# A Strassen feed-forward trunk: from two pairs of chunks in a looped body to three pairs written out, with half a down product behind each pair

## Chip, cores and metric

One Trainium2 (trn2) chip, one of its cores. The metric is device time of one execution in microseconds, the median of the runs. All times in the trace are microseconds from the start of the span.

## The reference

Two layers of x: (1, 256, 1024) in float32. Each layer is a feed-forward half step, a mixing stage, and a second feed-forward half step; a final RMS norm follows.

```python
def swiglu(h, w_gate, w_up, w_down):
    return (jax.nn.silu(h @ w_gate) * (h @ w_up)) @ w_down
...
    for l in range(DEPTH):
        x = x + 0.5 * swiglu(rms_norm(x, ffn1_norm[l]), ffn1_w_gate[l], ffn1_w_up[l], ffn1_w_down[l])
        h = rms_norm(x, mix_norm[l])
        z = h @ w_in[l]
...
        x = x + jnp.concatenate([a, m], axis=-1) @ w_out[l]
        x = x + 0.5 * swiglu(rms_norm(x, ffn2_norm[l]), ffn2_w_gate[l], ffn2_w_up[l], ffn2_w_down[l])
    return rms_norm(x, final_norm)
```

D_MODEL is 1024, D_FF is 2816. a is neighbourhood attention of 8 heads, m a multi-scale pooling; the change does not touch their arithmetic.

## The kernel before

**Tiles.** The 256 tokens are two tiles t of 128. D_FF is cut into 11 chunks of 256 columns. A weight unit is a tile of 128 x 2048 float32 (1 MB): half the contraction of a chunk's gate and up weights side by side (names a and b: rows 0 to 511 and 512 to 1023), or all the down weights of a chunk (d). For precision each operand is split into a high and a low part: ScalarE writes w_hi as a copy of w_raw (`split_hi`, L627; with the norm's gains L634), VectorE writes w_lo = w_raw - w_hi (`split_lo`, L984 and L995), both in two halves; and TensorE makes three products of each pair of tiles: hi by hi (L1397), hi by lo (L1398), lo by hi (L1400). A block is four 128-row pieces of a contraction, so 12 matmuls of 512 columns.

**An ordinary chunk.** `ordinary` (L1573) projects a chunk for one t with the whole contraction, 24 matmuls into bank t of PSUM. ScalarE makes the silu (L712), VectorE the gate (L1045) into `gated`. TensorE transposes the 128x256 result for both t in four transposes into bank 6 (L1506); ScalarE stores gt_hi (L701), VectorE gt_lo (L1051). `whole_down` (L1578) then multiplies by the chunk's down unit into banks 2 to 5, 12 matmuls for each t.

**A pair of chunks in Strassen's scheme.** Two chunks X and Y are projected together: the 2x2 blocks are the token tile, the half of the contraction, and the chunk. Seven block products (`seventh`, L1492) replace eight. Their weight operands are four loaded blocks B11, B12, B21, B22 and four sums made in place: T1 = B11 + B12, T2 = T1 + B22, T4 = B21 + T2 by VectorE (`add_units`, L1131, counted by `sum_ready`), and T3 by a DMA of GpSimd that accumulates onto B12 (`weight_sums`, L509, issued at L506, counted by `t3_loaded`). The activations' operands are A11, A12, A21, A22 and S1 to S4 in `xs_hi` and `xs_lo`. The order of products is B11 (bank 7), T1 (bank 0), B21 (7), B22 (0), T2 (bank 1), T3 (1), T4 (7); each counts up `m_ready`. ScalarE copies the first two results out (`copy_m`, L746), VectorE makes seven combinations (L1135, counted by `combined`) called c11, u, m5, p1, u, m5, u, then the gates of the pair (L1139) into `gated_x` and `gated`. T3's product overwrites bank 1, so TensorE waits for `combined` 7n+2, the first u.

**Slots and order.** There are five slots for w_raw, w_hi and w_lo: 0 to 2, and e and f, which exist in the feed-forward stages only (their memory overlaps that of the mix stage). In a stage a and b are the two slots of the gate and up units and d that of the down unit. All order is written out by hand, engine by engine: SyncE's queue in `load_ff` (L390), ScalarE's and VectorE's in their `ff_body` and `ff_stage` (L753, L796, L1121, L1199), TensorE's in L1586 and L1630. A unit may be split into a slot once the last products from it are done (`g0_used`, `gu_ready`, `down_used`, `m_ready`), and loaded once the unit before it has been split.

A stage has chunks 0, 1 and 2 in ordinary form, and a loop of two bodies. A body holds an ordinary chunk, a pair, a second ordinary chunk read from slots e and f, and four down products. The eleventh chunk is ordinary; its transposes are made for each t apart. The body on TensorE, from the fourth product on:

```python
                seventh(layer, ff, BANK_Z, b, 3 * j + 3, S4)
                seventh(layer, ff, BANK_Y, e, 3 * j + 1, S2)
                whole_down(layer, ff, i, d, 3 * j + 2)
                pe.wait_ge(combined, 7 * n + 2)
                seventh(layer, ff, BANK_Y, f, 3 * j + 1, S3)
                pe.wait_ge(combined, 7 * n + 1)
                seventh(layer, ff, BANK_X, a, 3 * j + 4, A22)
...
                ordinary(layer, ff, 2 * j + 3, 0, (e, f), units)
```

Of the kernel before, what the change touches and what calls it, by code (L numbers as in the profile page):

```python
# [24 lines left out]
D_MODEL = 1024  # L25
SEQ = 256
DEPTH = 2
# [25 lines left out]
SLOT_E, SLOT_F = 3, 4  # L53
BODIES = 2
N_ORDINARY = 3 + 2 * BODIES
# [18 lines left out]
def slot_counts(first, second, down, e, f):  # L74
# [3 lines left out]
    for stage in (FF1, None, FF2):  # L78
# [4 lines left out]
        else:  # L83
# [7 lines left out]

UNITS_BEFORE, UNITS_PER_LAYER = slot_counts(4 + 3 * BODIES, 3 + 3 * BODIES, 2 + 3 * BODIES,
                                            3 * BODIES, 3 * BODIES)
RAWS_BEFORE, RAWS_PER_LAYER = slot_counts(4 + 2 * BODIES, 3 + 3 * BODIES, 2 + 3 * BODIES,
                                          2 * BODIES, 2 * BODIES)

# [7 lines left out]
def trunk(nc, x, ffn1_norm, ffn1_w_gate, ffn1_w_up, ffn1_w_down, mix_norm, w_in, rpb, w_pool,  # L104
# [8 lines left out]
    with ctx:  # L113
# [8 lines left out]
        w_raw = [sb(f"w_raw{s}", [P, UNIT]) for s in range(SLOT_E)]  # L122
        w_hi = [sb(f"w_hi{s}", [P, UNIT], F32R) for s in range(SLOT_E)]
        w_lo = [sb(f"w_lo{s}", [P, UNIT], F32R) for s in range(SLOT_E)]
# [13 lines left out]
        with ExitStack() as feed_forward:  # L138
            def sb_ff(name, shape, dt=F32):
                return feed_forward.enter_context(nc.sbuf_tensor(name, shape, dt))  # L140

            xs_lo = sb_ff("xs_lo", [P, N_OPERANDS, 4, P], F32R)
            w_raw += [sb_ff("w_raw_e", [P, UNIT]), sb_ff("w_raw_f", [P, UNIT])]
            for s in ("e", "f"):
                w_hi.append(sb_ff(f"w_hi_{s}", [P, UNIT], F32R))
                w_lo.append(sb_ff(f"w_lo_{s}", [P, UNIT], F32R))
# [6 lines left out]
        final_gain = sb("final_gain", [P, D_MODEL])  # L153
# [166 lines left out]
        def pair_no(layer, ff, j):  # L320

            return ff_no(layer, ff) * BODIES + j

# [12 lines left out]
        def gt_no(layer, ff, i):  # L336

            return layer * (2 * (N_FF_CHUNKS + 1)) + ((ff["stage"] // 2) * (N_FF_CHUNKS + 1) + i)
# [9 lines left out]
        def _(sp):  # L348
# [41 lines left out]
            def load_ff(layer, ff, weights, begun=0):  # L390
                a, b = ff["g"]
                d, e, f = ff["d"], SLOT_E, SLOT_F

                def free(slot, k):
                    wait_raw_free(slot, unit_no(layer, ff["stage"], slot, k))

                for i in range(begun, 3):
                    for h, slot in enumerate((a, b)):
                        free(slot, i)
                        load_gate_up(layer, weights, i, h, slot)  # L400
                    if i == 1:
                        free(d, 0)
                        load_down(layer, weights, 0, d)

                sp.wait_ge(gu_ready[0], ord_no(layer, ff, 0) + 1)
                with sp.Fori(0, BODIES) as j:
                    i = 4 * j + 2
                    n = pair_no(layer, ff, j)
                    free(d, 3 * j + 1)
                    load_gate_up(layer, weights, i + 2, 0, e)  # L410
                    free(b, 3 * j + 2)
                    load_down(layer, weights, i - 1, d)
                    free(f, 3 * j)
                    load_gate_up(layer, weights, i + 1, 0, f)
                    free(a, 3 * j + 3)
                    load_gate_up(layer, weights, i + 2, 1, a)
                    free(b, 3 * j + 3)
                    load_gate_up(layer, weights, i + 1, 1, b)
                    free(d, 3 * j + 2)
                    load_down(layer, weights, i, d)  # L420
                    sp.wait_ge(sum_ready, 3 * n + 2)
                    load_gate_up(layer, weights, i + 3, 0, b)
                    free(f, 3 * j + 2)
                    load_gate_up(layer, weights, i + 3, 1, f)
                    free(d, 3 * j + 3)
                    load_down(layer, weights, i + 1, d)
                    sp.wait_ge(sum_ready, 3 * n + 3)
                    load_down(layer, weights, i + 2, e)
                    free(a, 3 * j + 5)
                    load_gate_up(layer, weights, i + 4, 0, a)  # L430
                    free(e, 3 * j + 3)
                    load_gate_up(layer, weights, i + 4, 1, b)
                free(b, 3 * BODIES + 2)
                load_down(layer, weights, LAST - 1, d)
                free(a, 3 * BODIES + 3)
                load_down(layer, weights, LAST, a)
# [40 lines left out]
        def _(pool):  # L477
# [31 lines left out]
            def weight_sums(layer, ff, weights, j):  # L509

                f = SLOT_F
                pool.wait_ge(sum_ready, 3 * pair_no(layer, ff, j) + 1)
                pool.wait_ge(raw_ready[f], raw_count(f, raw_no(layer, ff["stage"], f, 2 * j)))
                add_load(layer, weights, 4 * j + 3, 1, f, t3_loaded)
# [11 lines left out]
            def load_bias(layer):  # L526
                pool.wait_ge(gu_ready[1], ord_no(layer, FF1, 2 * BODIES + 1) + 1)
# [12 lines left out]
            for j in range(BODIES):  # L540
# [6 lines left out]
            for j in range(BODIES):  # L547
# [3 lines left out]
            for j in range(BODIES):  # L551
# [4 lines left out]
            for j in range(BODIES):  # L556
# [23 lines left out]
        def _(act):  # L580
# [13 lines left out]
            def load_params(layer):  # L594
                act.dma_start(w_pool_sb[:, :, :], w_pool[layer, :, :, :].rearrange("g c d -> c g d")
# [6 lines left out]
            def load_tables(layer):  # L602
                if layer == 0:
                    act.dma_start(mask[:, :], col_mask).then_inc(mask_loaded, 16)
# [1289 lines left out]
```

## Time and profile before

| | us |
|---|---|
| median of 3 runs | 915.77 |
| lowest and highest | 915.73, 916.33 |
| the profiled execution | 916.29 |
| its span, first to last instruction | 914.5 |
| TensorE busy in the span | 905.3 |
| VectorE busy | 704.0 |
| ScalarE busy | 539.3 |

Engines are named PE (TensorE), DVE (VectorE), ACT (ScalarE), POOL (GpSimd) and SP (SyncE). A matmul lasts longer than the distance to the next start, because matmuls are pipelined; the same holds to a smaller degree on DVE and ACT. In a timeline, instructions of the same line and tiles that follow without a gap are one row (x2).

### The profile page before, as it was taken

The page shows a single profiled execution, that of the slowest core. Times are in us where ns is not written, and L with a number is a line of the kernel's source. Part 1 is how long each engine was busy: PE and PEld are TensorE (multiplying, and loading weights), DVE is VectorE, ACT ScalarE, POOL GpSimd, SP SyncE. Part 2 cuts the span into 40 slices and gives each one's busy share as a digit, 9 for nine tenths or more (in the row PEclk, how much of TensorE's full clock was granted, in tenths as well). Part 3 has the DMA queues.
Part 4 walks back from the last instruction along what each step waited for, and adds up shares of the span by engine and source line. Part 5 has one row for each costly group of instructions (what it writes and reads, how often), then busy time and mean ns, then how long its engine had stood idle before and what let it go on. Part 6 is the DMA issues. An engine that isn't in the chain of part 4 may idle for free.

```text
span 914.5 us, 12693 instructions
## 1 busy us (share of the span) xinstructions
PE 905.3 (99%) x4217; PEld 741.0 (81%) x4217; DVE 704.0 (77%) x946; ACT 539.3 (59%) x793; POOL 47.1 (5%) x78
## 2 busy tenths in 40 slices
PE   8999999999999999999999999999999999999997
PEld 6788888887878888888888888888877888888886
DVE  5999599459757998597489986975787588968954
ACT  6775366457638566465385655644675496555633
POOL 1010010010001010100010101010100001001000
PEclk9999999999999999999999999999999999999999
DMA  7966747755245857675267676676434277675831
GB/s 244 347 170 233 275 92 278 240 176 186 93 126 166 307 116 277 213 216 211 92 227 280 141 278 199 207 235 232 138 141 145 84 265 230 218 273 118 274 116 47
DMA packets 131101, 180.76 MB, mean 198 GB/s; under 512 B 7664, under 2 KB 107296, under 8 KB 131056
## 3 DMA queue, kind: packets, MB, share of 16 engines
q1 hardware_dynamic: 117744, 165.43, 52.4%
q0 software_dynamic: 9984, 11.22, 7.4%
q10 hardware_dynamic: 3328, 3.54, 1.2%
q8 instruction: 25, 0.41, 0.2%
q14 instruction: 20, 0.16, 0.0%
HBM read 179.11 MB, written 2.07 MB: 198 GB/s over the span
## 4 chain that ended last, share of the span: by engine, by line
PE 94%; DMA 2%; DVE 2%; ACT 1%; SPq 1%; issue 1%; POOLq 0%; DVEq 0%; POOL 0%; ACTq 0%
PE ps L1397 28%; PE ps L1400 28%; PE ps L1398 28%; PE ps L1506 2%; DMA w_raw<-in_ffn_w_up_dram 1%; PE ps L1458 1%; PE ps L1407 1%; PE ps L1408 1%; PE ps L1480 1%; PE ps L1696 1%; PE ps L1712 1%; PE ps L1724 1%; PE ps L1740 1%; DMA w_raw_f<-in_ffn_w_up_dram 1%; SPq L376 0%
## 5 line engine op out<-in xcount | busy, mean ns | idle before, releaser
L984 DVE TENSOR_TENSOR w_lo<-w_raw,w_hi 128x1024 fp32r<-128x1024 f32 x184 | 216.5, 1218 | 86.4 <-ACT w_hi L627 85.9
L627 ACT ACTIVATE w_hi<-w_raw 128x1024 fp32r<-128x1024 f32 x168 | 167.2, 1049 | 91.0 <-PE ps L1400 91.0
L1397 PE MATMUL ps<-w_hi,gt_hi 128*128 128x512 f32 (+1 forms) x356 | 138.8, 390 | 0.0
L1398 PE MATMUL ps<-w_lo,gt_hi 128*128 128x512 f32 (+1 forms) x356 | 137.7, 387 | 0.0
L1397 PE MATMUL ps<-w_hi,xs_hi 128*128 128x512 f32 x288 | 114.0, 396 | 0.0
L1400 PE MATMUL ps<-w_hi,xs_lo 128*128 128x512 f32 x288 | 112.4, 390 | 0.0
L1398 PE MATMUL ps<-w_lo,xs_hi 128*128 128x512 f32 x288 | 112.2, 390 | 0.0
L1397 PE MATMUL ps<-w_hi,xt_hi 128*128 128x512 f32 x272 | 110.0, 404 | 1.0 <-DVE xt_lo L1009 0.8
L1400 PE MATMUL ps<-w_hi,gt_lo 128*128 128x512 f32 (+1 forms) x356 | 109.8, 387 | 0.0
L1398 PE MATMUL ps<-w_lo,xt_hi 128*128 128x512 f32 x272 | 106.1, 390 | 0.0
L1400 PE MATMUL ps<-w_hi,xt_lo 128*128 128x512 f32 x272 | 101.0, 391 | 0.0
L995 DVE SCALAR_TENSOR_TENSOR w_lo<-w_raw,gains,w_hi 128x512 fp32r<-128x512 f32 x128 | 88.0, 746 | 16.9 <-ACT w_hi L634 13.3
L634 ACT ACTIVATE w_hi<-w_raw,gains 128x512 fp32r<-128x512 f32 x120 | 76.6, 714 | 5.1 <-PE ps L1400 4.7
L1400 PEld LDWEIGHTS ps<-w_hi,gt_lo 128*128 128x128 f32 x356 | 66.9, 188 | 13.7
L1397 PEld LDWEIGHTS ps<-w_hi,gt_hi 128*128 128x128 f32 x356 | 66.9, 188 | 13.6 <-DVE gt_lo L1051 0.4
L1398 PEld LDWEIGHTS ps<-w_lo,gt_hi 128*128 128x128 f32 x356 | 66.9, 188 | 13.2
L1400 PEld LDWEIGHTS ps<-w_hi,xs_lo 128*128 128x128 f32 x288 | 54.0, 188 | 11.5
L1397 PEld LDWEIGHTS ps<-w_hi,xt_hi 128*128 128x128 f32 x272 | 51.1, 188 | 14.9 <-issue 3.0
L1398 PEld LDWEIGHTS ps<-w_lo,xs_hi 128*128 128x128 f32 x288 | 54.2, 188 | 10.7
L1397 PEld LDWEIGHTS ps<-w_hi,xs_hi 128*128 128x128 f32 x288 | 54.1, 188 | 10.6
L1400 PEld LDWEIGHTS ps<-w_hi,xt_lo 128*128 128x128 f32 x272 | 51.0, 188 | 11.1
L1398 PEld LDWEIGHTS ps<-w_lo,xt_hi 128*128 128x128 f32 x272 | 51.2, 188 | 8.9
(151 smaller groups left out, 1487.9 us busy)
## 6 DMA issues: line engine op xcount, KB each, us to landing
w_raw<-in_ffn_w_down_dram SPq DMA_DIRECT2D x72, 512.0 KB, 5.4
w_raw<-in_ffn_w_gate_dram SPq DMA_DIRECT2D x62, 512.0 KB, 4.6
w_raw<-in_ffn_w_up_dram SPq DMA_DIRECT2D x62, 512.0 KB, 5.7
w_raw<-in_w_in_dram SPq DMA_DIRECT2D x32, 512.0 KB, 4.7
w_raw_f<-in_ffn_w_gate_dram SPq DMA_DIRECT2D x16, 512.0 KB, 5.3
w_raw_f<-in_ffn_w_up_dram SPq DMA_DIRECT2D x16, 512.0 KB, 6.2
w_raw_e<-in_ffn_w_down_dram SPq DMA_DIRECT2D x16, 512.0 KB, 7.0
w_raw<-in_w_out_dram SPq DMA_DIRECT2D x16, 512.0 KB, 5.2
```

The costliest lines, as they stand in the source:

```text
L627: nc.scalar.activation(w_hi[slot][:, part], w_raw[raw][:, part], ACT.Copy).then_inc(hi_ready[slot], 2)
L634: nc.scalar.activation(w_hi[slot][:, part], w_raw[raw][:, part], ACT.Copy, scale=g).then_inc(hi_ready[slot], 1)
L984: nc.vector.tensor_tensor(w_lo[slot][:, part], w_raw[raw][:, part], w_hi[slot][:, part].bitcast(F32), ALU.subtract).then_inc(lo_ready[slot ...
L995: nc.vector.scalar_tensor_tensor(w_lo[slot][:, part], w_raw[slot][:, part], g, w_hi[slot][:, part].bitcast(F32), ALU.mult, ALU.subtract).t ...
L1397: nc.tensor.matmul(o, hi, wh, start=start, stop=False)
L1398: nc.tensor.matmul(o, hi, wl, start=False, stop=False)
L1400: last = nc.tensor.matmul(o, lo, wh, start=False, stop=bool(stop))
L1407: nc.tensor.matmul(out, hi, w_hi_part, start=start, stop=False)
L1408: nc.tensor.matmul(out, hi, w_lo_part, start=False, stop=False)
L1458: last = nc.tensor.matmul(ps[:, bank, :], xt_lo[:, 0, 4 * a + k, :], w_hi[slot][:, k * BANK:(k + 1) * BANK], start=False, stop=(a, k) == ( ...
L1480: last = nc.tensor.transpose(xt_bank(t, h)[:, k * P:(k + 1) * P], resid[:, t, c:c + P], ident[:, :])
L1506: last = nc.tensor.transpose(ps[:, 6, (k * TT + t) * P:(k * TT + t + 1) * P], source[:, t, k * P:(k + 1) * P], ident[:, :])
```

## The change

Each stage runs chunks 0, 1 and 2 in ordinary form, then pair 0 (chunks 3, 4), ordinary 5, pair 1 (6, 7), ordinary 8, pair 2 (9, 10). The loops are unrolled. Names of units ("5a", "B21.1", "T3.0", "d9") with two tables say which slot a unit is split into and which raw slot it is loaded into; slots e and f change places in memory. In a pair, only the t = 0 half of the ordinary chunk's down product stands between T2 and T3; the t = 1 half follows T4. In the last pair the transposes of X stand in the middle of this second half, the transposes of Y behind it. VectorE makes the sum T4 before c11, and T1's sum and split before the pair starts. The final gain is loaded into a raw slot late in the last stage; `pool_m` is loaded behind the second mix unit's split on ScalarE instead of in the feed-forward stage; GpSimd's bias loads wait for the sixth product of the last pair.

```diff
-BODIES = 2
-N_ORDINARY = 3 + 2 * BODIES
+PAIRS = 3
+N_ORDINARY = 2 + PAIRS
...
+SPLITS = dict(a=("0a", "1a", "B21.0", "T4.0", "B21.1", "T4.1", "B21.2", "T4.2", "d10"),
+              b=("0b", "1b", "B22.0", "d3", "B22.1", "d6", "B22.2"),
+              d=("d0", "d1", "d2", "d4", "d5", "d7", "d8"),
+              e=("2a", "B11.0", "T2.0", "5a", "B11.1", "T2.1", "8a", "B11.2", "T2.2", "d9"),
+              f=("2b", "T1.0", "T3.0", "5b", "T1.1", "T3.1", "8b", "T1.2", "T3.2"))
...
 SyncE, load_ff, behind the first pair's loads
+                summed(0, 2)
+                gate_up("5a", 5, 0)
+                split("d2")
+                gate_up("5b", 5, 1)
+                summed(0, 3)
+                down(3)
+                split("T3.0")
+                down(4)
+                split("T4.0")
+                gate_up("B11.1", 7, 0)
+                split("5a")
+                gate_up("B12.1", 6, 0)
+                split("5b")
+                gate_up("B21.1", 7, 1)
+                split("d3")
+                gate_up("B22.1", 6, 1)
+                split("d4")
+                down(5)
...
 ScalarE, ff_stage, ahead of the first pair
+                unit("B21.0", (g0_used, ord_no(layer, ff, 1) + 1))
+                silu_of(layer, ff, 2, 0)
+                unit("B11.0", (g0_used, ord_no(layer, ff, 2) + 1))
+                silu_of(layer, ff, 2, 1)
+                unit("B22.0")
+                split_sum(layer, ff, "T1", 0, (sum_ready, 3 * n + 1),
+                          (gu_ready[1], ord_no(layer, ff, 2) + 1))
+                unit("d2", (down_used, down_no(layer, ff, 3)))
...
 ScalarE, last_pair
+                pair_begun(layer, ff, j)
+                split_unit(layer, ff, f"d{x}", (m_ready, 7 * n + 5))
+                act.wait_ge(combined, 7 * n + 4)
+                silu_pair(p1, 0, 1)
...
+                silu_pair(m5, 1, 0)
+                act.wait_ge(combined, 7 * n + 7)
+                silu_pair(u, 1, 1)
+                store_gt_hi(layer, ff, x, 1)
+                split_unit(layer, ff, f"d{y}", (m_ready, 7 * n + 7))
+                store_gt_hi(layer, ff, y)
...
 VectorE, ff_stage, ahead of the first pair
+                gate(layer, ff, 2, 0)
+                unit(layer, ff, "B11.0")
+                first_sum(layer, ff, 0)
+                gate(layer, ff, 2, 1)
+                unit(layer, ff, "B21.0")
+                unit(layer, ff, "T1.0")
+                unit(layer, ff, "B22.0")
...
 VectorE, pair_begun
+                add_units(layer, ff, f"B11.{j}", f"B22.{j}")
+                unit(layer, ff, f"d{o}")
+                unit(layer, ff, f"T2.{j}")
+                store_gt_lo(layer, ff, o)
+                dve.wait_ge(sum_ready, 3 * n + 2)
+                split_done(layer, ff, f"B21.{j}")
+                add_units(layer, ff, f"B21.{j}", f"B11.{j}")
                 dve.wait_ge(m_copied, 2 * n + 1)
                 dve.wait_ge(m_ready, 7 * n + 3)
                 combine(c11, ps[:, BANK_X, :], p1, ALU.add)
+                unit(layer, ff, f"T3.{j}")
                 gate_pair(c11, gated, 0, 0, 4 * n + 1)
                 dve.wait_ge(m_ready, 7 * n + 5)
                 combine(u, ps[:, BANK_Y, :], p1, ALU.add)
...
+                unit(layer, ff, f"T4.{j}")
                 gate_pair(p1, gated_x, 0, 1, 4 * n + 2)
...
 VectorE, last_pair
+                split_lo(slot, m, raw=raw, halves=(0,))
+                second_column(n)
+                gate_pair(m5, gated_x, 1, 0, 4 * n + 3)
+                last_block(n)
+                split_lo(slot, m, raw=raw, halves=(1,))
+                gate_pair(u, gated, 1, 1, 4 * n + 4)
+                store_gt_lo(layer, ff, x, 1)
+                unit(layer, ff, f"d{y}")
+                store_gt_lo(layer, ff, y)
...
 TensorE, pair
+                seventh(layer, ff, BANK_Y, f"T2.{j}", S2)
+                whole_down(layer, ff, o, ts=(0,))
                 pe.wait_ge(combined, 7 * n + 2)
+                seventh(layer, ff, BANK_Y, f"T3.{j}", S3)
                 pe.wait_ge(combined, 7 * n + 1)
+                seventh(layer, ff, BANK_X, f"T4.{j}", A22)
...
 TensorE, ff_stage
+                ordinary(layer, ff, 2, 0, 2, {4: lambda: transpose_gated(layer, ff, 1)})
+                ordinary(layer, ff, 2, 1, 2)
+                whole_down(layer, ff, 1)
+                pair(layer, ff, 0)
+                for j in range(1, PAIRS):
+                    x, y, o = 3 * j, 3 * j + 1, 3 * j + 2
+                    n = pair_no(layer, ff, j - 1)
+                    whole_down(layer, ff, o - 3, ts=(1,))
+                    pe.wait_ge(combined, 7 * n + 4)
+                    ordinary(layer, ff, j + 2, 0, o)
+                    transpose_x(layer, ff, j - 1)
+                    pe.wait_ge(combined, 7 * n + 6)
+                    ordinary(layer, ff, j + 2, 1, o, {4: lambda: transpose_y(layer, ff, j - 1)})
+                    whole_down(layer, ff, x, buf=1)
+                    whole_down(layer, ff, y)
+                    pair(layer, ff, j)
+
+                x, y = LAST - 1, LAST
+                whole_down(layer, ff, LAST - 2, ts=(1,),
+                           after={(1, 0): lambda: transpose_x(layer, ff, PAIRS - 1)})
+                transpose_y(layer, ff, PAIRS - 1)
```

## Rows read from the trace of the kernel before

**Rows 1.** The page: busy time of each engine, granted clock in 40 slices, the chain.
```profile
PE 905.3 (99%) x4217; PEld 741.0 (81%) x4217; DVE 704.0 (77%) x946; ACT 539.3 (59%) x793; POOL 47.1 (5%) x78
...
PEclk9999999999999999999999999999999999999999
...
PE 94%; DMA 2%; DVE 2%; ACT 1%; SPq 1%; issue 1%; POOLq 0%; DVEq 0%; POOL 0%; ACTq 0%
```
**Rows 2.** Groups: line, engine, operation, count | busy us, mean ns | idle before.
```profile
L984 DVE TENSOR_TENSOR w_lo<-w_raw,w_hi 128x1024 fp32r<-128x1024 f32 x184 | 216.5, 1218 | 86.4 <-ACT w_hi L627 85.9
L627 ACT ACTIVATE w_hi<-w_raw 128x1024 fp32r<-128x1024 f32 x168 | 167.2, 1049 | 91.0 <-PE ps L1400 91.0
```
**Rows 3.** Timeline of TensorE at T3's product, first pair: start, duration, instruction.
```profile
343.45 0.39 PE L1397 MATMUL ps<-w_hi_f,xs_hi 128*128 128x512 f32 x1
343.67 0.39 PE L1398 MATMUL ps<-w_lo_f,xs_hi 128*128 128x512 f32 x1
```
**Rows 4.** Timeline of TensorE around a set of transposes.
```profile
312.56 0.60 PE L1506 MATMUL ps<-ident,gated 128*128 128x128 f32 x4
...
313.23 0.39 PE L1398 MATMUL ps<-w_lo,xs_hi 128*128 128x512 f32 x1
```
**Rows 5.** Timeline of VectorE in the first pair of the second feed-forward stage.
```profile
326.95 2.35 DVE L984 TENSOR_TENSOR w_lo<-w_raw,w_hi 128x1024 fp32r<-128x1024 f32 x2
329.22 2.28 DVE L1131 TENSOR_TENSOR w_raw_e<-w_raw_e,w_raw 128x2048 f32<-128x2048 f32 x1
331.42 2.35 DVE L984 TENSOR_TENSOR w_lo<-w_raw,w_hi 128x1024 fp32r<-128x1024 f32 x2
...
335.96 0.68 DVE L1051 TENSOR_TENSOR gt_lo<-ps,gt_hi 128x512 fp32r<-128x512 f32 x1
336.56 0.68 DVE L1135 TENSOR_TENSOR normed<-ps,normed 128x512 f32<-128x512 f32 x1
337.16 2.35 DVE L984 TENSOR_TENSOR w_lo_f<-w_raw_f,w_hi_f 128x1024 fp32r<-128x1024 f32 x2
339.43 0.48 DVE L1139 SCALAR_TENSOR_TENSOR gated<-normed,rstd_scaled,silu 128x256 f32<-128x256 f32 x1
339.82 2.28 DVE L1131 TENSOR_TENSOR w_raw<-w_raw,w_raw_e 128x2048 f32<-128x2048 f32 x1
342.02 0.68 DVE L1135 TENSOR_TENSOR normed<-ps,normed 128x512 f32<-128x512 f32 x1
342.74 0.69 DVE L1135 TENSOR_TENSOR normed<-normed 128x512 f32<-128x512 f32 x1
```
**Rows 6.** Timeline of TensorE in the ordinary chunk of slots e and f.
```profile
351.38 0.39 PE L1400 MATMUL ps<-w_hi_e,xs_lo 128*128 128x512 f32 x1
351.75 0.50 PE L1397 MATMUL ps<-w_hi_f,xs_hi 128*128 128x512 f32 x1
```
**Rows 7.** Timeline of ScalarE in the same pair as rows 5.
```profile
329.56 0.60 ACT L746 ACTIVATE normed<-ps 128x512 f32<-128x512 f32 x1 [0.18 <-PE ps L1400]
...
337.27 0.51 ACT L750 ACTIVATE silu<-normed,rstd 128x256 f32<-128x256 f32 x1 [1.30 <-DVE normed L1135]
```
**Rows 8.** Timeline of TensorE: start of chunk 2 and of the pair.
```profile
307.12 0.39 PE L1397 MATMUL ps<-w_hi,xs_hi 128*128 128x512 f32 x1
...
323.91 0.39 PE L1397 MATMUL ps<-w_hi_e,xs_hi 128*128 128x512 f32 x1
```
**Rows 9.** DMAs: three of the page's issues (KB, us to landing); L506 alone.
```profile
w_raw<-in_ffn_w_up_dram SPq DMA_DIRECT2D x62, 512.0 KB, 5.7
w_raw<-in_w_in_dram SPq DMA_DIRECT2D x32, 512.0 KB, 4.7
pool_m<-in_pool_matrix_dram ACTq DMA_DIRECT2D x2, 1024.0 KB, 7.6
...
DMA to landing us min/median/max: 6.1/7.2/9.9
```
**Rows 10.** Timeline of TensorE at the start of the kernel.
```profile
1.47 2.93 PE L1833 MATMUL ps<-zeros 128*128 128x512 f32 x6 [1.47 <-DVE zeros L972]
```

More of the change, by code:

```diff
@@ L390, in load_ff, with into @@
             def load_ff(layer, ff, weights, begun=0):
[L391 to L400, printed above, removed]
+                def into(unit):
+                    return raw_of(layer, ff, unit)[0]
@@ new lines, in split, with summed, gate_up, down @@
+                def split(unit):
+                    slot, n = split_of(layer, ff, unit)
+                    sp.wait_ge(lo_ready[slot], 4 * n + 5)
+                def summed(j, count):
+                    sp.wait_ge(sum_ready, 3 * pair_no(layer, ff, j) + count)
+                def gate_up(unit, chunk, half):
+                    load_gate_up(layer, weights, chunk, half, into(unit))
+                def down(chunk):
+                    load_down(layer, weights, chunk, into(f"d{chunk}"))
+                for i in range(begun, 2):
+                    for h in range(2):
+                        if i == 0:
+                            wait_raw_free(*first_unit(layer, ff, h))
+                        else:
+                            split("0" + "ab"[h])
+                        gate_up(f"{i}" + "ab"[h], i, h)
@@ L433, in load_ff @@
[L433 to L436, printed above, removed]
+                gate_up("2a", 2, 0)
+                gate_up("2b", 2, 1)
+                split("d0")
+                down(1)
+                split("1a")
+                gate_up("B11.0", 4, 0)
+                split("1b")
+                gate_up("B12.0", 3, 0)
+                split("2a")
+                gate_up("B21.0", 4, 1)
@@ L438, in load_mix @@
+                split("8a")
+                gate_up("B12.2", 9, 0)
+                split("8b")
+                gate_up("B21.2", 10, 1)
+                split("d6")
+                gate_up("B22.2", 9, 1)
+                split("d7")
+                down(8)
+                summed(2, 2)
+                down(9)
+                split("d8")
+                down(10)
+                split("T4.2")
             def load_mix(layer):
@@ L550, in _ @@
             rstd_of(3)
-            for j in range(BODIES):
+            for j in range(PAIRS):
                 weight_sums(1, FF1, first, j)
@@ L1571, in first_gate_up, with ordinary @@
                     last.then_inc(gu_ready[t], 1)
-            def ordinary(layer, ff, i, t, slots, units, before={}, scaled=True):
+            def ordinary(layer, ff, i, t, chunk, before={}, scaled=True):
                 pe.wait_ge(gated_ready[t], ord_no(layer, ff, i))
-                gate_up(layer, ff, t, slots, units, before, scaled).then_inc(gu_ready[t], 1)
-            def whole_down(layer, ff, i, slot, k, first=False, buf=0):
-                n = unit_no(layer, ff["stage"], slot, k)
-                for t in range(TT):
+                gate_up(layer, ff, t, chunk, before, scaled).then_inc(gu_ready[t], 1)
```

457 lines of the change are left out of this document (212 added, 245 removed).

## The prediction

> **What bounds the kernel now.** I read the page first: TensorE is busy for 905.3 of 914.5 us at the full granted clock, and is 94% of the chain that ended last [rows 1]. So the time is a count of matmuls, unless somebody makes TensorE wait. The groups by form come next: VectorE's `w_lo` subtractions (a unit is two of them) are by far its largest group [rows 2]. The timeline of TensorE then gives the real price of a matmul: starts follow each other after 0.227 us (343.45, 343.67; 512 columns), not after the 0.39 that one lasts [rows 3]. Twelve make a block: 2.72 us. A set of four transposes costs 0.45 (312.56 to 313.23 less one matmul) [rows 4]. Last I read VectorE's timeline through a pair. It is gapless from 326.95 on, and what matters there is the step from start to start: a unit's `w_lo` 2.27, a weight sum 2.20, a gate 0.39, a `gt_lo` 0.60, a combination 0.60, or 0.72 where the next one reads it [rows 5]. ScalarE's half unit lasts 1.05 [rows 2]. For a handover between two other engines I allow 0.1; `c11` to silu took 0.03 (337.24 to 337.27), a product to ScalarE 0.2 [rows 5, 7].
>
> **What is removed.** In a stage there were 2 pairs and 7 ordinary chunks; now there are 3 and 5. A pair takes 7 blocks where two ordinary chunks take 8, so each of the four stages loses one block, 12 matmuls: 48 x 0.227 = 10.9 us off a TensorE that has no slack. Down products and transposes stay as many. The ordinary chunk that read slots e and f goes as well, and with it a small wait in the middle of its first half (351.38 to 351.75, and 0.50 instead of 0.39 for the matmul after it: 0.25 us) [rows 6]; four of the kind make 1.0. Together 11.9 us.
>
> **What VectorE gets.** A body now has 12 unit splits, 3 sums, 7 combinations, 6 gates and 3 `gt_lo`: 27.2 + 6.6 + 4.5 + 2.4 + 1.8 = 42.5 us. TensorE's body has 17 blocks of 12 and three sets of transposes: 46.3 + 1.4 = 47.7. VectorE fits, with 5 us to spare, but the order is fixed, so each pair has to be walked. I count from the start of B11's product. B11, T1, transposes, B21, B22, T2, half a down product: T3's product is due at 6 x 2.72 + 0.45 = 16.8. It needs bank Y, so it waits for the combination of `u` (`combined` 7n+2).
>
> *Later pairs (8 of 12).* T1's product ends at 5.44, ScalarE's copy of `m5` starts 0.2 later (in the profile 329.56, behind a product that began at 323.91 + 2.72) and takes 0.6; the first half of T2's `w_hi` takes 1.05, and `w_lo` starts 0.1 behind it, at 7.4 [rows 2, 7, 8]. Then 2.27 + 0.60 + 2.20 (the sum into B21) + 0.60 + 2.27 (T3) + 0.39, and `u` ends at 16.4. It is in time by 0.4 us. After it VectorE has waits of its own (1.8 us before `gt_lo` of the first pair chunk), so nothing piles up. Cost: none, hidden by half a down product; if the 0.4 is not there, each tenth more costs 0.8 us over the eight.
>
> *First pair of a stage (4 of 12).* Here the cover is too thin. I place it in the second feed-forward stage of the profile, where chunk 2 starts at 307.12 and the pair at 323.91 [rows 8]. B11 is split into slot e, which chunk 2 has just used, so its `w_hi` waits for `g0_used` at 307.12 + 3 x 2.72 + 0.45 = 315.7. ScalarE 0.2 later, a first half of 1.05, 0.1: `w_lo` of B11 at 317.1. From there VectorE is full: B11 2.27, sum 2.20, gate 0.39, B21, T1, B22 6.81 and 0.1 of small waits reach 328.9. What follows (sum, `d`, T2, `gt_lo`, `c11`, T3, gate, sum, `u`) are the instructions that lasted from 329.22 to the end of `u` at 342.70 [rows 5], so 13.5 us again, whatever their order: 342.4. T3's product is due at 323.91 + 16.8 = 340.7; the old one began at 343.45 only because a whole down product stood ahead of it [rows 3]. TensorE waits 1.7, plus 0.1 and the 0.11 by which the first matmul after a wait is longer [rows 6]: 1.85 us (1.7 to 1.9 by the rounding) in each stage, 7.4 in all. VectorE is level again by the first pair chunk's `gt_lo`.
>
> *Last pair, end of a stage (4).* Nothing ordinary stands behind it now. The last product ends at 22.3 and only half a down product (2.72) and the transposes of X (0.45) cover the rest. VectorE: `u` from 15.7, the two other combinations to 17.8, T4 to 20.0, gate, half of `d9` to 21.6, two combinations to 22.8, ScalarE's silu 0.1 + 0.51 [rows 7], gate 23.9 (which holds the transposes of X by 0.4), last combination 24.5, the other half 25.6, gate 26.0, `gt_lo` of X 26.7. The transposes of Y were due at 22.3 + 2.72 + 0.45 = 25.4: 1.3 us each, 5.2 in all. Next in line is `gt_lo` of Y, at 29.7 against 29.9 for the down product that reads it; that is hidden by X's down product.
>
> **Loads and queues.** A body asks SyncE for 10 units in 47.7 us instead of 13 in 60.6, the same rate. The tightest is B21 of the next pair: issued when the split of the ordinary chunk's second unit ends (26.1), wanted by ScalarE at 31.9, while such a load lands 5.7 us after its issue [rows 9]; ScalarE has 2 us to give before VectorE asks for it. In the queue d1 now stands ahead of B11 and B12, which are wanted 10 us later. The accumulating DMA of GpSimd is issued a third time; its slowest landed after 9.9 us [rows 9], and T3 asks for it 12 us or more after the sum. GpSimd's bias loads wait for the last pair's sixth product, which ends 19 us before the stage does, and are read only in the mix stage, behind the splits of its units 2 and 3. `pool_m` (1 MB, 7.6 us to land [rows 9]) moves behind mix unit 2 on ScalarE's queue and is read after six of the eight column projections; it costs between nothing and 2.9 us in each layer (its landing less the 4.7 of a mix weight [rows 9]); I take nothing, since the mix weights are asked for ahead of their splits. All at nothing. The bodies are also no longer loops: TensorE's sequencer has no share in the chain that ended last [rows 1], so there is nothing to win. The Trainium skill ("Advanced Engine Details and Errata", Control Flow Timing) gives about 108 ns for a compare-and-branch; by that figure eight iterations would be at most an estimated 0.9 us, and no row shows any of it on the path.
>
> **Sum.** -11.9 + 7.4 + 5.2 = +0.7 us. The profiled execution (span 914.5, 916.29 with what lies around it) becomes a span of 915.2 and 917.0; the median of the runs shown lies 0.5 lower, so 916.5. A measurement of this kernel can tell about 0.2% (1.8 us) from no change. My terms rest on chains of some 20 steps; I take 1.3 to 2.3 for the first pair and 0.9 to 1.8 for the end, so -3.1 to +4.5: 912.7 to 920.3.
>
> **Rivals.**
> - **The first pair doesn't wait** (faster; 0.15): if `u` were ready by 340.7, only the end would pay: -11.9 + 5.2, 909 us. For it: the old first pair made it by 0.7 us. Against: these 0.7 came from 2.72 us more of down products, and VectorE has no gap from 317.1 on. If neither place paid, 904 (0.05).
> - **The thin cover of the later pairs fails** (slower; 0.2): the place is the same wait for `combined` 7n+2, and it decides as soon as copy, split or silu are 0.4 us later than in rows 5 and 7, as by a `d` split of ScalarE in front of the copy. With 0.6 us in each of eight: +4.8, 921.3 us. For it: 0.4 out of 16.8 is little. Against: the same steps ran here without gaps.
> - **The clock falls in the new pauses** (0.03): the first six matmuls, at the lower of the two levels, took 2.93 us, 0.49 each [rows 10]; twelve such behind each 1.85 us pause add 4 x 12 x 0.26 = 12.6: 929 us. The granted clock is full in every slice today [rows 1], with no pause of this length to judge by. The Trainium skill ("TensorE: Matmul & The Clock Gate", HAM oscillation) says that waits between matmul groups can send the array back to half rate.
> - **It doesn't do what it says**: that no block goes away is excluded by the count, 84 instead of 96 matmuls.
>
> **Chances.** Forecast 0.57, whose range lies mostly within 0.2% of 915.8 but spills over on both sides. Faster 0.24 (0.20 of the rivals, 0.04 of the spill), same 0.44, slower 0.32. The range, 911 to 921, takes in the terms' bounds and the near parts of the first two rivals.
>
> **What would show it.** 4 fewer matmuls of `w_lo` with `xs` in a stage; T3's product behind VectorE's `u` once a stage with some 1.8 us of idle TensorE, and not in later pairs; the transposes of Y behind `gt_lo` about 1.3 us; VectorE near 775 us busy (3 units, 3 sums and 7 combinations more a stage); clock still full. I am wrong if T3 starts without a pause in the first pair, if it pauses in the others, or if a `w_hi` waits for a load.

## The result, and the profile after

Twenty runs of each kernel: 917.37 us (916.56 to 918.98) against 915.96 (915.54 to 916.40) before. The ratio is 1.0016, with a 95% interval of 1.0009 to 1.0023, so the change is no gain; at most it loses a quarter of a per cent. The forecast was 916.5 us, in a range from 911 to 921. The profiled execution of after took 918.16 us, its span is 916.5 (914.5 before, 915.2 forecast).

The page comes first: busy times, granted clock and chain, and two groups (count | busy us, mean ns | idle before and who ended it).

```profile
PE 897.2 (98%) x4169; PEld 731.7 (80%) x4169; DVE 773.5 (84%) x1006; ACT 570.7 (62%) x821; POOL 57.4 (6%) x86
...
PEclk9999999999999999999999999999999999999999
...
PE 78%; DVE 12%; issue 4%; DMA 2%; ACT 2%; SPq 1%; DVEq 0%; POOLq 0%; ACTq 0%; POOL 0%
...
L1080 DVE TENSOR_TENSOR w_lo<-w_raw,w_hi 128x1024 fp32r<-128x1024 f32 x104 | 122.0, 1218 | 18.4 <-ACT w_hi L703 17.9
...
L1516 PE MATMUL ps<-w_hi_f,xs_hi 128*128 128x512 f32 x192 | 76.3, 398 | 7.0 <-DVE normed L1233 7.0
```

Against [rows 1] the page shows three things. 48 matmuls are gone (4217 to 4169). VectorE works 69.5 us more (704.0 to 773.5; 775 was forecast). And the chain that ended last runs over VectorE for 12% of the span, where it was 2%: TensorE now has somebody to wait for. Who, the list of TensorE's waits tells (us in total, times, longest). Of its rows these are the ones that the kernel before doesn't have:

```profile
PE ps L1516 <- DVE normed L1233: 7.0, 4, 1.8
PE ps L1625 <- DVE gt_lo L1147: 3.1, 4, 0.8
...
PE ps L1625 <- DVE gated_x L1237: 0.7, 4, 0.2
PE ps L1599 <- DVE resid L1100: 0.2, 1, 0.2
```

Three waits, four times each, once a stage: at T3's product, at the transposes of Y, at the transposes of X. The fourth row is a single one. A matmul's end lies later than the next could start, so idle time is shorter than what a wait costs. The cost is read from start to start. In the first pair of the second stage, TensorE:

```profile
340.24 0.61 PE L1519 MATMUL ps<-w_hi,gt_lo 128*128 128x512 f32 x2
342.59 0.50 PE L1516 MATMUL ps<-w_hi_f,xs_hi 128*128 128x512 f32 x1 [1.73 <-DVE normed L1233]
342.92 0.39 PE L1517 MATMUL ps<-w_lo_f,xs_hi 128*128 128x512 f32 x1
```

The second of the two matmuls at 340.24 begins 0.227 later, at 340.47, so T3's was due at 340.69; it began at 342.59. That is 1.90 us, within 0.03 the same in all four stages. The matmul after it starts 0.33 later and not 0.227, which adds 0.11: 2.01 us in all, where the forecast, with the same 0.11 in it, had 1.85. VectorE's timeline says why the start is late:

```profile
317.16 2.36 DVE L1080 TENSOR_TENSOR w_lo_e<-w_raw,w_hi_e 128x1024 fp32r<-128x1024 f32 x2 [1.45 <-ACT w_hi_e L703]
319.63 2.29 DVE L1216 TENSOR_TENSOR w_raw<-w_raw 128x2048 f32<-128x2048 f32 x1
...
329.04 2.28 DVE L1216 TENSOR_TENSOR w_raw<-w_raw,w_raw_f 128x2048 f32<-128x2048 f32 x1
...
341.45 0.48 DVE L1237 SCALAR_TENSOR_TENSOR gated<-normed,rstd_scaled,silu 128x256 f32<-128x256 f32 x1
341.85 0.68 DVE L1233 TENSOR_TENSOR normed<-ps,normed 128x512 f32<-128x512 f32 x1
```

It waits for the copy into slot e until 317.16 and from there has no gap up to `u`, which ends at 342.53 (forecast: 317.1 and 342.4). In the second pair, by contrast, `u` is in time, here VectorE's row and TensorE's:

```profile
389.26 0.68 DVE L1233 TENSOR_TENSOR normed<-ps,normed 128x512 f32<-128x512 f32 x1
```
```profile
390.42 0.39 PE L1516 MATMUL ps<-w_hi_f,xs_hi 128*128 128x512 f32 x1
```

`u` ends at 389.94 and T3's product starts at 390.42 with no idle time noted. At the end of the stage, TensorE and then VectorE:

```profile
445.26 0.66 PE L1625 MATMUL ps<-ident,gated_x 128*128 128x128 f32 x4 [0.18 <-DVE gated_x L1237]
...
446.68 0.62 PE L1519 MATMUL ps<-w_hi,gt_lo 128*128 128x512 f32 x2
448.08 0.63 PE L1625 MATMUL ps<-ident,gated 128*128 128x128 f32 x4 [0.78 <-DVE gt_lo L1147]
```
```profile
444.72 0.48 DVE L1237 SCALAR_TENSOR_TENSOR gated_x<-normed,rstd_scaled,silu 128x256 f32<-128x256 f32 x1 [0.58 <-ACT silu L820]
445.12 0.69 DVE L1233 TENSOR_TENSOR normed<-ps,normed 128x512 f32<-128x512 f32 x1
445.72 1.22 DVE L1080 TENSOR_TENSOR w_lo_e<-w_raw_e,w_hi_e 128x1024 fp32r<-128x1024 f32 x1
446.86 0.48 DVE L1237 SCALAR_TENSOR_TENSOR gated<-normed,rstd_scaled,silu 128x256 f32<-128x256 f32 x1
447.25 0.68 DVE L1147 TENSOR_TENSOR gt_lo<-ps,gt_hi 128x512 fp32r<-128x512 f32 x1
```

X's transposes were due 0.227 after 444.69, the start of the matmul ahead of them: 0.34 late. Y's were due at 447.14: 0.94 late. Together 1.28 (forecast 1.3), without what the first instructions after a wait take longer.

One thing was not forecast. In layer 1 ScalarE waits 3.58 us for the first weights of the mix stage, and behind that the transposes of the residual begin 0.33 late. ScalarE, then TensorE:

```profile
634.82 2.56 ACT L710 ACTIVATE w_hi<-w_raw,gains 128x512 fp32r<-128x512 f32 x4 [3.58 <-DMA w_raw<-in_w_in_dram]
```
```profile
638.97 1.26 PE L1599 MATMUL ps<-ident,resid 128*128 128x128 f32 x8 [0.17 <-DVE resid L1100]
```

### The profile page after: what moved, and what is told of

Read it like the earlier page. It is cut to its first block, busy times and chain, and to the rows that moved or that the text cites. A ratio compares the mean times of both kernels' runs of the same rounds, so it can differ in the third digit from the quotient of the medians.

```text
span 916.5 us, 11513 instructions
## 1 busy us (share of the span) xinstructions
PE 897.2 (98%) x4169; PEld 731.7 (80%) x4169; DVE 773.5 (84%) x1006; ACT 570.7 (62%) x821; POOL 57.4 (6%) x86
## 4 chain that ended last, share of the span: by engine, by line
PE 78%; DVE 12%; issue 4%; DMA 2%; ACT 2%; SPq 1%; DVEq 0%; POOLq 0%; ACTq 0%; POOL 0%
PE ps L1516 23%; PE ps L1519 23%; PE ps L1517 23%; DVE w_lo_f L1080 3%; DVE normed L1233 2%; PE ps L1625 2%; DVE w_lo L1080 2%; DVE w_lo_e L1080 2%; DMA w_raw<-in_w_in_dram 1%; DMA w_raw<-in_ffn_w_up_dram 1%; PE ps L1526 1%; PE ps L1577 1%; PE ps L1527 1%; DVE w_raw_e L1216 1%; PE ps L1599 1%
## 5 line engine op out<-in xcount | busy, mean ns | idle before, releaser
L1080 DVE TENSOR_TENSOR w_lo<-w_raw,w_hi 128x1024 fp32r<-128x1024 f32 x104 | 122.0, 1218 | 18.4 <-ACT w_hi L703 17.9
L1516 PE MATMUL ps<-w_hi,gt_hi 128*128 128x512 f32 (+1 forms) x322 | 125.6, 390 | 0.0
L703 ACT ACTIVATE w_hi<-w_raw 128x1024 fp32r<-128x1024 f32 x88 | 88.2, 1051 | 59.1 <-PE ps L1519 56.4
L1516 PE MATMUL ps<-w_hi_f,xs_hi 128*128 128x512 f32 x192 | 76.3, 398 | 7.0 <-DVE normed L1233 7.0
L820 ACT ACTIVATE silu<-normed,rstd 128x256 f32<-128x256 f32 x48 | 24.5, 511 | 88.4 <-DVE normed L1233 88.4
L1516 PE MATMUL ps<-w_hi_e,xs_hi 128*128 128x512 f32 x192 | 75.5, 393 | 0.0
L1519 PE MATMUL ps<-w_hi_f,xs_lo 128*128 128x512 f32 x192 | 75.0, 391 | 0.0
L1519 PE MATMUL ps<-w_hi_e,xs_lo 128*128 128x512 f32 x192 | 74.8, 390 | 0.0
L1517 PE MATMUL ps<-w_lo_f,xs_hi 128*128 128x512 f32 x192 | 74.8, 390 | 0.0
L1517 PE MATMUL ps<-w_lo_e,xs_hi 128*128 128x512 f32 x192 | 74.7, 389 | 0.0
```

The lines of the kernel that those rows point to most:

```text
L703: nc.scalar.activation(w_hi[slot][:, part], w_raw[raw][:, part], ACT.Copy).then_inc(hi_ready[slot], 2)
L820: nc.scalar.activation(silu[:, s, :], source[:, 0:FC], ACT.Silu, scale=rstd[:, t, :]).then_inc(pair_silu, 1)
L1080: nc.vector.tensor_tensor(w_lo[slot][:, part], w_raw[raw][:, part], w_hi[slot][:, part].bitcast(F32), ALU.subtract).then_inc(lo_ready[slot ...
L1516: nc.tensor.matmul(o, hi, wh, start=start, stop=False)
L1517: nc.tensor.matmul(o, hi, wl, start=False, stop=False)
L1519: last = nc.tensor.matmul(o, lo, wh, start=False, stop=bool(stop))
```

## The experiments

The theory on trial is the forecast's sum: TensorE's saved blocks are given back in two places, in each stage 1.90 us in the first pair and 1.28 at the end, both behind VectorE's fixed order. Its rivals: something else sets the time at these places, so that mending them brings nothing; or the rest lies in the clock or in the loads. All kernels are edits of the changed one, so "gain" is against 917.37.

| kernel | us (lowest to highest) | ratio to before, 95% |
|---|---|---|
| whole down product in the first pair | 908.84 (908.5 to 909.87) | 0.9928 (0.9911 to 0.9944) |
| B21's split earlier | 912.05 (911.76 to 912.89) | 0.9962 (0.9947 to 0.9976) |
| second pair bare | 928.75 (928.20 to 929.99) | 1.0144 (1.0127 to 1.0161) |
| other order at the stage's end | 915.44 (914.9 to 917.84) | 1.0000 (0.9991 to 1.0010) |
| bias loads later | 917.21 (916.26 to 918.80) | 1.0016 (1.0007 to 1.0025) |
| first and fourth | 906.91 (906.61 to 907.58) | 0.9904 (0.9888 to 0.9919) |
| first, fourth and fifth | 906.37 (906.13 to 906.59) | 0.9896 (0.9881 to 0.9911) |
| whole down product in the last pair | 925.50 (925.36 to 927.05) | 1.0104 (1.0089 to 1.0119) |

**The whole down product ahead of T3, in the first pair alone.**

```diff
-                whole_down(layer, ff, o, ts=(0,))
+                whole_down(layer, ff, o, ts=(0, 1) if j == 0 else (0,))
...
-                    whole_down(layer, ff, o - 3, ts=(1,))
+                    if j > 1:
+                        whole_down(layer, ff, o - 3, ts=(1,))
```

> Edit: in the first pair of each stage the whole down product of chunk 2 stands ahead of T3's product, as in the kernel before; pairs 1 and 2 keep the half. Theory (in the first pair VectorE brings u 1.7 us too late for the thin cover, so TensorE idles 1.9 us once a stage): the due time moves 2.72 us back, the wait for u is gone, 4 x 1.9 = 7.6 us less than the changed kernel's 917.4, so 909.8 us; ratio to the kernel before 0.993. The old body had 0.7 us of margin at this place and the new one would have 0.8. Rival (the wait is only moved, since the second half no longer stands behind T4 and VectorE is late for the ordinary chunk that follows): the same 917 us, with a wait at chunk 5's first matmul or at its slot.

908.84 us, a gain of 8.5 from moving twelve matmuls a stage ahead of two products. The list of TensorE's waits has lost its first row; what is left of the new ones:

```profile
PE ps L1625 <- DVE gt_lo L1147: 3.1, 4, 0.8
...
PE ps L1625 <- DVE gated_x L1237: 0.7, 4, 0.2
```

The cover is what decides: 2.72 us more of it remove the pause. The second stage, measured as in the table at the end of this section, is 2.02 us shorter (173.53 for 175.55), which is the 1.90 and the 0.11; four times that is 8.1 of the 8.5. The rest is within what single executions differ by.

**VectorE splits B21 ahead of chunk 2's gate and of B11.** It has 1.45 us of idle time there.

```diff
 VectorE, ff_stage
+                unit(layer, ff, "B21.0")
                 gate(layer, ff, 2, 0)
                 unit(layer, ff, "B11.0")
...
-                unit(layer, ff, "B21.0")
```

> Edit: only the order of VectorE ahead of the first pair: the split of B21.0 (a slot that is free early) is made before the gate of chunk 2 and the split of B11.0, in time in which VectorE waits for ScalarE. Half down product as in the changed kernel. Theory (u is late because VectorE has no gap from B11.0's split on; the 2.2 us it idled just before are the missing time): u comes about 2.1 us earlier, the wait falls from 1.9 us to 0 or a few tenths, 7 to 7.6 us less than 917.4, so 910 to 910.5 us. Rival (u is held by something else than VectorE's own queue, such as the accumulating load or ScalarE's T2 and T3 copies): unchanged, 917 us, and VectorE shows an idle time between B11.0's split and u.

912.05 us: 5.3 of the 7 to 7.6 expected. The pause fell to between 0.57 and 0.74, not to nothing. VectorE's timeline shows where the earlier start went:

```profile
321.43 2.36 DVE L1080 TENSOR_TENSOR w_lo_f<-w_raw,w_hi_f 128x1024 fp32r<-128x1024 f32 x2 [0.85 <-ACT w_hi_f L719]
```

It comes to T1 sooner, and there waits 0.85 us for ScalarE (the copy of T1 into slot f), whose order was left as it was. So the cause is VectorE's chain, as in the theory, and what is late next is ScalarE.

**The later pairs: the second one without any down product ahead of T3.** This tests the 0.4 us by which the others make it.

```diff
-                whole_down(layer, ff, o, ts=(0,))
+                if j != 1:
+                    whole_down(layer, ff, o, ts=(0,))
...
-                    whole_down(layer, ff, o - 3, ts=(1,))
+                    whole_down(layer, ff, o - 3, ts=(0, 1) if j == 2 else (1,))
```

> Edit: in pair 1 of each stage the whole down product stands behind T4 and nothing stands ahead of T3's product. Theory (in the later pairs the half down product covers the wait for u with some 0.4 us of margin): the cover of 2.72 us gone leaves a wait of about 2.3 us plus 0.2 of restart in four places, 9 to 10 us more than 917.4, so about 927 us. Rival (the later pairs have ample margin since VectorE has 5 us to spare in a body): a wait well under 1 us in each, 917 to 920 us.

928.75 us, 11.4 more. Of 2.72 us of cover taken away 2.28 came back as a pause, in each stage, so 0.44 had been margin: the thin margin of the forecast, measured. 4 x 2.28 is 9.1, with the longer first matmul 9.6. The profiled span grew by 10.9, and what shows behind one of these pauses accounts for the rest:

```profile
392.15 0.50 PE L1516 MATMUL ps<-w_hi_f,xs_hi 128*128 128x512 f32 x1 [2.13 <-DVE normed L1233]
...
393.73 0.63 PE L1516 MATMUL ps<-w_hi_f,xs_hi 128*128 128x512 f32 x1
394.16 0.63 PE L1517 MATMUL ps<-w_lo_f,xs_hi 128*128 128x512 f32 x1
394.59 0.63 PE L1519 MATMUL ps<-w_hi_f,xs_lo 128*128 128x512 f32 x1
```

From 393.73 on seven matmuls follow each other after 0.43 us, not 0.227. The granted clock of 393.6 to 396.7 is 0.50: it fell to its lower level, 1.2 GHz, though only once in four. From the start of T3's product to that of the fifteenth matmul it took 4.91 us, behind the pause of the first pair 3.32, so this fall cost 1.6 us. That had not been expected, and later kernels look for it.

**The end of the stage: `second_column` ahead of the first half of d9's split.**

```diff
 VectorE, last_pair
+                second_column(n)
                 split_lo(slot, m, raw=raw, halves=(0,))
-                second_column(n)
```

> Edit: in the last pair VectorE makes the first half of d9's split after the two combinations of the second column instead of before them, so that it falls into the time in which ScalarE makes the silu. Theory (the end of a stage waits for VectorE's serial chain of combination, silu, gate, gt_lo): the transposes of X no longer wait (0.35 us) and those of Y wait 0.6 instead of 0.95 us or less; 4 x 0.65 = 2.6 us less than 917.4, about 914.8 us. Rival (the end waits for the last product's result and ScalarE, not for VectorE's queue): no change, 917.4 us.

915.44 us, 1.9 less instead of 2.6. X's wait is gone and Y's is 0.66 instead of 0.94, which makes 0.62 in each stage, 2.5 in four. In layer 1 the next one in line took some of it back, the residual's transposes, which wait longer than before:

```profile
637.12 0.55 PE L1599 MATMUL ps<-ident,resid 128*128 128x128 f32 x3 [0.48 <-DVE resid L1100]
```

**Bias loads behind the stage.** In layer 1 GpSimd's bias loads start at 623.2, in the same microsecond as SyncE's loads for the first mix units. Here they wait for the last chunks' down products.

```diff
-                pool.wait_ge(m_ready, 7 * pair_no(layer, FF1, PAIRS - 1) + 6)
+                pool.wait_ge(down_used, down_no(layer, FF1, LAST + 1))
```

> Edit: GpSimd's four bias loads wait for the down product of chunk 9 at the end of the stage instead of the sixth product of the last pair, 13 us later. Theory (in the changed kernel they go out at the same moment as SyncE's first mix weights, 623.2 and 623.3, which then land after 11 us instead of 5; ScalarE waits 3.6 us for them and the transposes of the residual 0.33): the mix weights land after 5 to 6 us, ScalarE waits for nothing there, and the time falls by 0.3 to 0.8 us, to 916.6 to 917.1; the bias is still read in time. Rival (the mix weights are slow because two units are asked for together, whatever GpSimd does): landing stays at 11 us and so does the time, 917.4.

The mechanism is as expected. The DMA issues between 622 and 640 us (KB each, median us to landing), after and then this kernel:

```profile
w_raw<-in_w_in_dram SPq DMA_DIRECT2D x8, 512.0 KB, 7.0
q_t<-bias_scratch POOLq DMA_DIRECT2D x2, 219.0 KB, 6.4
k_t<-bias_scratch POOLq DMA_DIRECT2D x2, 219.0 KB, 8.8
```
```profile
w_raw<-in_w_in_dram SPq DMA_DIRECT2D x8, 512.0 KB, 5.7
```

ScalarE's wait fell from 3.58 to 0.16 us:

```profile
632.64 2.57 ACT L710 ACTIVATE w_hi<-w_raw,gains 128x512 fp32r<-128x512 f32 x4 [0.16 <-DMA w_raw<-in_w_in_dram]
```

The time didn't follow: 917.21 against 917.37, less than the runs differ among each other. Whether this edit gains anything by itself stays open. Its profiled execution was disturbed by the clock once more, this time behind a pause that the changed kernel has too, the first one at T3. The stretch from 72 to 80 us of after, then of this kernel (length, busy time of PE, PEld, DVE, ACT and POOL with their counts, granted clock, DMA share, GB/s):

```profile
72.00:80.00 8.00, 6.27 (x28) 4.83 (x27) 7.86 (x11) 6.01 (x7) 0.00 (x0) 1.00 0.77 265
```
```profile
72.00:80.00 8.00, 6.24 (x21) 4.67 (x20) 7.86 (x10) 5.03 (x7) 0.00 (x0) 0.79 0.74 269
```

Seven matmuls fewer in the same 8 us, at a mean clock of 0.79. From T3's start to the transposes of the next residual this execution took 115.78 us and the changed kernel 114.16, so the fall cost 1.6 us. It is probably not the only one: the three slowest of this kernel's eleven executions (918.63, the profiled one, 918.78 and 918.80) have a mean granted clock of 0.997, the eight others 0.998 or more.

**First and fourth together, then with the bias loads later.**

> Edit: whole down product ahead of T3 in the first pairs, and the last pair's VectorE order of the run before (first half of d9's split after the second column); bias loads where the changed kernel has them. Theory (the two waits are in different stretches and add up): 908.8 - 1.9 = 906.9 us. Rival (each was measured against the same hidden second limit): 908 us or more.

> Edit: all three, whole down product in the first pairs, VectorE's order in the last pair, bias loads 13 us later. Theory: with the bias loads out of the way the 0.64 us that the transposes of the residual waited in the run with the new order alone is gone too, so 1 us better than that pair of edits alone: 905.5 to 906.2 us, 1.1% faster than the kernel before. Rival (the residual's transposes wait for VectorE's queue and not for the weights): no better than without the bias edit, about 907 us.

906.91 and 906.37 us. The first is as expected, so the two edits add up. The second is 0.2 above what was expected, and 0.54 below the first where 1 was expected, with ranges that just don't overlap (906.61 to 907.58, 906.13 to 906.59; four executions each): so the bias loads are worth about half a microsecond, once the pauses are shorter. The traces put it at the right place: FF1 and mix of layer 1, measured as in the table below, take 260.0 us in the first and 259.2 in the second. This is the best version, 1.0% under the kernel before. Of the new waits one is left:

```profile
PE ps L1625 <- DVE gt_lo L1147: 2.0, 4, 0.5
```

**The whole down product ahead of T3, in the last pair instead.** It takes the cover from the stage's end.

```diff
-                whole_down(layer, ff, o, ts=(0,))
+                whole_down(layer, ff, o, ts=(0, 1) if j == PAIRS - 1 else (0,))
...
-                whole_down(layer, ff, LAST - 2, ts=(1,),
-                           after={(1, 0): lambda: transpose_x(layer, ff, PAIRS - 1)})
+                transpose_x(layer, ff, PAIRS - 1)
```

> Edit: in the last pair only, the whole down product of chunk 8 stands ahead of T3, and nothing but the transposes stands behind T4. Theory (VectorE's serial chain behind T4's product sets the end, and the half down product behind it hides part): T4's result comes 2.7 us later, the transposes of Y start 1.2 to 1.4 us later than now against the work already done, 4 x 1.25 = 5 us more than 917.4: 922.4 us. Rival (VectorE's own backlog, not T4's result, sets the end, so it does not matter where the cover stands): 917.4 us.

925.50 us, 8.1 more. The transposes of Y come 2.73 us late each, 1.45 above the 1.28 of the two waits before: 5.8 in four. That alone would be 923.2; 922.4 was expected. Three of the four pauses are followed by the lower clock. The first of them, the one pause with none, and the last:

```profile
180.95 1.08 PE L1625 MATMUL ps<-ident,gated 128*128 128x128 f32 x4 [2.57 <-DVE gt_lo L1147]
181.69 0.77 PE L1516 MATMUL ps<-w_hi_e,gt_hi 128*128 128x512 f32 x1
```
```profile
451.88 0.63 PE L1625 MATMUL ps<-ident,gated 128*128 128x128 f32 x4 [2.57 <-DVE gt_lo L1147]
452.26 0.48 PE L1516 MATMUL ps<-w_hi_e,gt_hi 128*128 128x512 f32 x1
```
```profile
906.34 0.63 PE L1625 MATMUL ps<-ident,gated 128*128 128x128 f32 x4 [2.56 <-DVE gt_lo L1147]
...
909.00 0.63 PE L1517 MATMUL ps<-w_lo_e,gt_hi 128*128 128x512 f32 x1
909.42 0.63 PE L1516 MATMUL ps<-w_hi_e,gt_hi 128*128 128x512 f32 x1
```

At 180.95, and in the same way at 635.16, the first transposes are slow already (0.74 us to the next start, not 0.38; granted clock 0.50). At 906.34 they run at full speed, and the clock falls some 1.4 us later. Against the pause without a fall the three cost 1.5, 1.4 and 1.6 us, 4.5 in all. The longer pause makes the second stage 1.36 longer (176.91 us for 175.55), 5.4 in four. That is 9.9, beside a span longer by 8.9; the 1.0 between them is where single executions differ, behind the kernel's start and in layer 1 (see the next table).

**The changed kernel again, unchanged, three times.** The question is whether its own pauses of 1.90 us lower the clock, which would explain that its runs spread over 2.4 us and those of before over 0.9. The three had the same expectation in substance; that of the first:

> The changed kernel itself, one more look. Theory (each pause of 2.1 us ahead of T3's product can be followed by a fall of TensorE's clock to the lower level, in some executions and not in others, as behind such a pause at 74.1 us in the run with the later bias loads; this is what spreads the changed kernel over 916.6 to 919.0 us where the kernel before spreads over 915.5 to 916.4): out of three looks one or more shows 7 or so matmuls at 0.43 us from start to start within a few us behind a pause, and that execution is 1.3 to 1.5 us longer for each such stretch; without any the span is 916.5. Rival (that fall belonged to that run's chip and has nothing to do with the pauses): no such stretch, or one where TensorE had not paused.

917.61, 917.01 and 917.11 us (before on the same chip: 916.04), spans 916.0, 915.4 and 915.5. No fall in any of them, so this expectation missed: with the profile shown above, 16 such pauses of the changed kernel and not one slow matmul behind them. The four spans average 915.85. Four stretches of each execution, in us: from the span's start to the second tile's transposes of the residual (14.29 in before), and then each time from the second tile's transposes of one residual to the first tile's of a later one (TensorE's timeline, the tiles ps and resid):

| us | before | after | three repeats | bias later |
|---|---|---|---|---|
| kernel's start | 14.29 | 14.73 | 14.26, 14.64, 14.21 | 14.72 |
| layer 0: FF1 | 174.43 | 173.90 | 173.86, 173.84, 173.74 | 175.19 (with the fall) |
| layer 0: FF2, the second stage | 175.17 | 175.55 | 175.59, 175.57, 175.56 | 175.55 |
| layer 1: FF1 and mix | 261.37 | 262.72 | 262.75, 261.78, 262.46 | 261.99 |

The four spans of the changed kernel lie 1.1 us apart, and the first and the last of these stretches account for it; the second stage doesn't move by more than 0.04. In the twenty executions of the changed kernel the slowest, 918.98, is also the only one with a mean granted clock below 0.998 (0.997, as in the executions with one fall above). That points to a fall in it, but no trace of it shows one.

## Why the prediction came out as it did

**Matmuls removed: right.** 48 fewer, 10.9 us. The small wait of the old chunk of slots e and f is in the second stage's trace of before (0.24 us) and nothing like it in that of after.

**First pair waits: right in mechanism, 7.4 us too small.** T3's start is 1.90 late in each stage, and with the longer first matmul a pause costs 2.01, 8.0 in four. The forecast's own parts were 1.7, 0.1 and 0.11, which make 1.91 and not 1.85; the rest is rounding in a long walk. Slot e's copy sets the start of VectorE's chain, its length does the rest; a longer cover removed the whole wait. The rival that it wouldn't wait (909 us) is refuted for this kernel; its time is what the first experiment got.

**Later pairs don't wait: right.** The margin of 0.4 us was 0.44 by the experiment that took the cover away.

**End of the stage, 5.2 us: right, a little small.** 1.28 four times, 5.1, with both parts as in the walk (0.4 and in all 1.3; 0.34 and 1.28). The first instructions behind the two waits add nearly 0.1 in each stage. The other order took half of the wait away.

**The two waits together are the term that was mis-sized most.** The second stage, which neither the kernel's start nor layer 1's loads touch, grew by 0.38 to 0.42 us in all four executions, where the forecast's terms give 0.18. With 2.72 and 0.24 saved, the waits cost 3.34 to 3.38 a stage and not 3.15: some 0.9 us in four, as much as the whole 0.87 between forecast and median; the next two items, one too long and one too short, nearly offset each other.

**"Loads and queues. All at nothing": this step missed, by a small amount.** The forecast checked when the bias loads are read, not what starts beside them: in layer 1 the first mix weights. They landed late enough for a wait of 3.58 us on ScalarE, of which 0.33 came through to TensorE in the profiled execution. That is one of the three signs of being wrong that the forecast named, a `w_hi` that waits for a load. In the three repeats ScalarE waited 2.9 to 3.5 us there, and TensorE's list has no wait for it. FF1 and mix of layer 1 together grew by 0.4 to 1.4 us in these four executions, where one stage like the second would give 0.4. With the bias loads moved they grew by 0.6, inside that spread, and the time can't be told from after; with the two other edits made, moving them brought 0.5. So the only size that the runs show for the bias loads is 0.5 us where nothing stood. What else makes the spread (the transfer of `pool_m` behind mix unit 2 is among what could) wasn't taken apart. The walk also miscounts SyncE's units, 10 and 13 for a body; the listings have 9 and 12, and one more comes from GpSimd. The rate stays about the same.

**What the forecast didn't have at all: the kernel's start.** Layer 0's first stage got 0.5 to 0.7 us shorter, while the second got 0.4 longer. Most of that 1.0 is one wait in the profile of before, which is at most 0.21 in the four of after:

```profile
15.93 0.50 PE L1397 MATMUL ps<-w_hi,xt_hi 128*128 128x512 f32 x1 [0.82 <-DVE xt_lo L1009]
```

There is one profile of before with it, and why it went was not tested. It offsets what the waits and the loads cost beyond their terms, so it is in part luck that the sum came within 0.1% of the median.

**The clock: the forecast's price was wrong, its chance low enough.** The rival had twelve matmuls at 0.49 behind each pause, 12.6 us. In the changed kernel's traces there is none. The profile doesn't show the six matmuls of [rows 10] at the lower level either: it has the granted clock of 1.4 to 4.4 us as full, and at 0.49 they are slower than the matmuls in the falls, so what held them stays open. What a fall costs, where one came, is 1.4 to 1.6 us, with matmuls at 0.43.

So the result is a saving of some 11.9 us against waits that cost about 13.4 (four times 3.36), not a change without effect: with one pause removed and the other halved, by two moves in the written order, the same three pairs come out 1% below the kernel before.

## What to carry to other kernels

Taking work off the bound engine pays only as far as the engine that feeds it is in time at each place: walk both orders from the last event that holds the feeder (here the copy into slot e) to the wait, for the first, a middle and the last round apart, since the first and the last differ. Work that doesn't depend on the feeder is cover; put it where the feeder is late, by the amount it is late (here one more half of a down product in one pair of three). And a load moved to a new place should be checked for what starts in the same microsecond, not only for when it is read.

## What the runs showed of the hardware

TensorE's clock fell to its lower level after short pauses, which was not expected from [rows 1]. There are five falls in the thirteen profiles, each behind such a pause. Two of them looked alike: TensorE stood for 2.1 or 2.5 us from start to start, ran six matmuls at full speed (1.6 us), and then had seven at 0.43 from start to start and 0.63 long, before it was at 0.227 again. In the last pair's experiment it stood for about 3 us; once the fall came 1.4 us after the restart, and twice the clock was low from the first transposes on. It is a matter of chance, more so for a longer pause: one of 32 pauses of about 2.1 us (at T3 in the first pair: none of 16 in the changed kernel, one of four with the later bias loads, none of 12 in the second-pair, stage-end and last-pair experiments); one of four at 2.5 us; three of four at about 3 us. Each cost 1.4 to 1.6 us beside the pause itself. The Trainium skill ("TensorE: Matmul & The Clock Gate", HAM oscillation) says that waits between groups of matmuls can throttle the array again, so that the next group starts cold. The traces agree on the fall; the next group started slow behind two of the five, and behind the other three it began at full speed and slowed 1.4 to 1.6 us later.
